# First scan of a two-layer hybrid trunk: outer and score products from split parts, placed behind the state's reading

**Profile.** The page is one execution under the profiler, slowest core; times in us unless marked ns, Lnnn a source line. Parts: engine busy times, 40 slices in busy tenths (PEclk is TensorE's granted clock), DMA queues, the critical chain, the costliest instruction groups (busy, mean ns, idle before and its releaser), DMA issues.

```text
span 1557.1 us, 21463 instructions
## 1 busy us (share of the span) xinstructions
PE 1457.7 (94%) x8514; PEld 1223.7 (79%) x8514; DVE 784.0 (50%) x1012; ACT 429.3 (28%) x911; POOL 375.3 (24%) x304
## 2 busy tenths in 40 slices
PE   6999999984999989999999899999999989999997
PEld 5777879983788779999999888978876667777775
DVE  4224412222444437455556799989933554444431
ACT  4314612102222214333332422212221351111111
POOL 3202023325111112221221211223342352222200
PEclk9999999996999999999999999999999999999998
DMA  5421213436545413445346222235355684555520
GB/s 195 144 75 55 88 61 116 145 121 226 183 168 168 127 57 92 103 109 136 96 113 201 73 81 69 69 96 182 102 202 155 225 252 133 159 151 163 156 82 28
DMA packets 206637, 200.81 MB, mean 129 GB/s; under 512 B 62792, under 2 KB 168792, under 8 KB 206288
## 3 DMA queue, kind: packets, MB, share of 16 engines
q1 hardware_dynamic: 199952, 187.99, 39.7%
q10 hardware_dynamic: 6592, 11.54, 2.7%
HBM read 132.39 MB, written 67.09 MB: 128 GB/s over the span
## 4 chain that ended last, share of the span: by engine, by line
PE 41%; DVE 13%; issue 4%; ACT 3%; SPq 2%; DMA 1%; POOL 0%; ACTq 0%; POOLq 0%; DVEq 0%
PE banks L1821 11%; PE banks L2477 11%; PE banks L1755 9%; DVE gdn L2025 6%; PE banks L2557 2%; PE banks L2525 2%; PE banks L2527 2%; DVE gdn L2022 1%; PE banks L1651 1%; PE banks L1675 1%; PE banks L2536 1%; PE banks L2543 1%; DVE gdn L2030 1%; DMA gdn<-in_gdn_w_out 1%; ACT gdn L1889 1%
## 5 line engine op out<-in xcount | busy, mean ns | idle before, releaser
L1755 PE MATMUL banks<-hn_hi,gdn 128*128 128x352 f32 x1488 | 304.1, 330 | 0.0
L1755 PEld LDWEIGHTS banks<-hn_hi,gdn 128*128 128x128 f32 x1488 | 245.1, 191 | 4.1 <-issue 2.7
L2000 POOL TENSOR_TENSOR gdn<-gdn,gdn 128x1024 fp32r<-128x1024 f32 x31 | 93.6, 3019 | 329.7 <-ACT gdn L1857 329.7
L1821 PE MATMUL banks<-gdn,hn_hi 128*128 128x512 f32 x512 | 162.0, 396 | 0.4 <-DVE gdn L2032 0.4
L2025 DVE SCALAR_TENSOR_TENSOR gdn<-gdn,conv_taps,gdn 128x1040 f32<-128x1040 f32 x96 | 160.1, 1668 | 3.4
L1755 PE MATMUL banks<-hn_lo,gdn 128*128 128x352 f32 x744 | 160.2, 324 | 0.0
L1755 PEld LDWEIGHTS banks<-hn_lo,gdn 128*128 128x128 f32 x744 | 127.4, 190 | 0.0
L677 PE MATMUL ai_p<-ai_whi,hn_hi 128*128 128x512 f32 x288 | 117.1, 406 | 5.1 <-DVE ai_wlo L528 2.1
L1821 PEld LDWEIGHTS banks<-gdn,hn_hi 128*128 128x128 f32 x512 | 95.5, 188 | 26.5 <-issue 2.9
L677 PE MATMUL ai_p<-ai_whi,hn_lo 128*128 128x512 f32 x288 | 115.1, 400 | 0.0
L677 PE MATMUL ai_p<-ai_wlo,hn_hi 128*128 128x512 f32 x288 | 115.0, 399 | 0.0
(11 more groups left out here) (277 smaller groups left out, 2431.5 us busy)
## 6 DMA issues: line engine op xcount, KB each, us to landing
gdn<-in_gdn_w_in SPq DMA_DIRECT2D x32, 512.0 KB, 4.2
ai_st<-in_gla_w_in SPq DMA_DIRECT2D x32, 256.0 KB, 4.8
gdn_kq<-gdn SPq DMA_DIRECT2D x16, 512.0 KB, 3.8
gdn_v<-gdn SPq DMA_DIRECT2D x16, 512.0 KB, 3.4
gdn<-in_gdn_w_in SPq DMA_DIRECT2D x32, 256.0 KB, 4.4
gdn<-gdn_kq SPq DMA_DIRECT2D x16, 512.0 KB, 3.6
gdn<-gdn_ek SPq DMA_DIRECT2D x16, 512.0 KB, 5.1
gdn<-gdn_v SPq DMA_DIRECT2D x32, 256.0 KB, 6.3
```

Source lines behind the costliest of these rows:

```text
L1755: last = pe.matmul(a[:, b, 0:m], w[n % 2][:, kt, :], x[:, kt, PAD + s:PAD + s + m], start=(kt == 0 and e == 0), stop=(kt == KT - 1 and e = ...
L1821: mm = pe.matmul(z_bank(grp * TT + t), x[:, kt, P + t * P:P + (t + 1) * P], z_half(w, p_), start=(kt == 0 and e == 0), stop=(kt == KT - 1 ...
L2000: pool.tensor_tensor(lo[n % 2][:, :, :], st[n % 2][:, :, :], hi[n % 2][:, :, :].bitcast(F32), ALU.subtract).then_inc(S("ni_wlo"), 1)
```

**Timings so far.**

| | before |
|---|---|
| time, median of 3 | 1558.48 us (1558.11 to 1559.36) |
| the profiled execution | 1558.92 us, its span 1557.1 us |
| busy over the span | PE 94%, weight loads 79%, VectorE 50%, ScalarE 28%, GpSimd 24% |
| nine scan steps | first outer product at 361.3 us, last outputs' transposes at 541.6 us |
| outer products in a steady step (L917) | 8 instructions, 1.89 us |
| scores x v in a steady step (L954) | 8 instructions, 1.99 us, started 0.25 to 0.39 us late for VectorE's mask |
| the mask on VectorE (L1071) | 0.72 us |
| the moved norm on VectorE (L1060) | 1.28 us, at 445.63 us in the step shown |
| two evictions of 128x512 on ScalarE (L1103), two low parts on VectorE (L1041) | 1.08 us, 1.29 us |
| gating the output on VectorE (L1081) | 4 instructions, 1.66 us, at 453.77 us in the step shown |
| split of a 128x1024 tile on ScalarE (L800) | 1.06 us |
| output projection's first start (L984) | 390.26 us |

**Computes.**

```python
def gla_chunk_scan(q, k, v, log_a, s0, c):
    q, k, v, log_a = (to_chunks(t, c) for t in (q, k, v, log_a))
    b = jnp.cumsum(log_a, axis=3)
    b_last = b[:, :, :, -1:, :]
    q_in = q * jnp.exp(b)
    k_in = k * jnp.exp(-b)
    k_out = k * jnp.exp(b_last - b)
    a_intra = jnp.where(causal, jnp.einsum('bhnid,bhnjd->bhnij', q_in, k_in), 0.0)
    o_intra = jnp.einsum('bhnij,bhnjv->bhniv', a_intra, v)

    def step(s, inp):
        q_c, k_c, v_c, dec = inp
        o = jnp.einsum('bhid,bhdv->bhiv', q_c, s)
        s = s * dec[..., None] + jnp.einsum('bhid,bhiv->bhdv', k_c, v_c)
        return s, o
...
    # gla_mixer, behind the scan
    o = rms_norm(o, head_norm) * jax.nn.silu(z.astype(f32)).reshape(b, l, GLA_HEADS, GLA_DV)
    return o.reshape(b, l, GLA_V).astype(h.dtype) @ w_out
...
    # reference: h = h + mixer(rms_norm(h, gla_norm)); the next layer starts with its own rms_norm of h
```

**Modification.** In `gla_scan` the outer products and the products of scores and v become three fp32r products each, over high and low parts of `ko`, `v` and the scores. ScalarE makes the high parts of `ko` and `v` for the next step (`high_parts`), right behind this step's squares and after a wait for all five loads of the next tile; GpSimd makes the low parts for the next step (`low_parts`) right behind this step's `rsqrt`, VectorE those of step 0. The scores' high part is ScalarE's, the low part VectorE's. `outer` moves from the start of the step to behind the state's reading. The norm `normed` moves on VectorE from the end of a step to behind the scores' mask in the step after. In the last turn of the queue the residual's load moves behind the loads of the next layer's weights. The high parts lie in a part of the buffers `hn_hi` and `hn_lo`; `low_parts` and `next` are new.

```diff
@@ -817,8 +820,15 @@
+        ko_places = (low.end, LATE + 5152)
         ko = [low.take([P, GH, P]), A.at(LATE + 5152, [P, GH, P])]
+        ko_lo = [A.at(n, [P, GH, P], F32R) for n in ko_places]
+        v_places = (low.end, LATE)
         v = [low.take([P, GH, GDV]), A.at(LATE, [P, GH, GDV])]
+        v_lo = [A.at(n, [P, KT, P], F32R) for n in v_places]
+        seventh = slice((NT - 2) * P, (NT - 1) * P)
+        v_hi, ko_hi, at_hi = T.hn_hi[:, :, seventh], T.hn_lo[:, 0:GH, seventh], T.hn_lo[:, GH:2 * GH, seventh]
+        at_lo = T.hn_lo[:, 0:GH, (NT - 1) * P:TP]
...
@@ -844,6 +854,18 @@
         NLOAD = 5
         W_FIRST, W_REST = range(3), range(3, KT)
 
+        def by_128(x):
+            return x.rearrange("p (a b) -> p a b", b=P)
+
+        def low_parts(eng, s):
+
+            wait(eng, S("as_vhi"), s.t * 2 + 1)
+            eng.tensor_tensor(v_lo[s.j][:, :, :], v[s.j][:, :, :].rearrange("p h (a b) -> p (h a) b", b=P),
+                              v_hi.bitcast(F32), ALU.subtract).then_inc(S("as_vlo"), 1)
+            wait(eng, S("as_vhi"), s.t * 2 + 2)
+            eng.tensor_tensor(ko_lo[s.j][:, :, :], ko[s.j][:, :, :], ko_hi.bitcast(F32), ALU.subtract)\
+               .then_inc(S("as_klo"), 1)
+
         def is_last(s):
 
             return isinstance(s.t, int) and s.t == NT - 1
@@ -893,10 +915,12 @@
             with sp.Fori(0, (NT - 3) // 2) as i:
                 turn(Step(i * 2, 0, i), Step(i * 2 + 2, 0, i + 1))
                 turn(Step(i * 2 + 1, 1, i), Step(i * 2 + 3, 1, i + 1))
-            turn(Step(NT - 3, 0, (NT - 3) // 2), Step(NT - 1, 0, (NT - 1) // 2))
+            load(Step(NT - 1, 0, (NT - 1) // 2))
+            store(Step(NT - 3, 0, (NT - 3) // 2))
             sp.wait_ge(S("as_o"), NT - 1)
             sp.wait_ge(S("as_og"), GH * (NT - 1))
             H.load_weights(sp)
+            load_residual(Step(NT - 1, 0, (NT - 1) // 2))
             store(Step(NT - 2, 1, (NT - 2) // 2))
             sp.wait_ge(S("as_y"), 2 * NT)
             H.load_small(sp)
@@ -913,8 +937,11 @@
             def outer(s):
 
                 wait(pe, S("as_su"), s.t * 4)
+                wait(pe, S("as_klo"), s.t + 1)
                 for h in range(GH):
-                    mm = pe.matmul(pU[:, h, :], ko[s.j][:, h, :], v[s.j][:, h, :], start=True, stop=True)
+                    for e, (k_, v_) in enumerate(((ko_hi, v_hi), (ko_hi, v_lo[s.j]), (ko_lo[s.j], v_hi))):
+                        mm = pe.matmul(by_128(pU[:, h, :]), k_[:, h, :], v_[:, 2 * h:2 * h + 2, :], start=(e == 0),
+                                       stop=(e == 2))
                 mm.then_inc(S("as_u"), 1)
 
             def scores(s):
@@ -937,8 +964,6 @@
 
             def scan(s, has2):
                 arrived(s)
-                if not is_last(s):
-                    outer(s)
                 wait(pe, S("as_otlo"), s.t * 2)
                 if isinstance(s.t, int) and s.t == 0:
                     pe.wait_ge(S("as_init"), 2)
@@ -949,10 +974,14 @@
                     mm = pe.matmul(pO[:, h, :], qk[s.j][:, h, 2, :], St[:, h, :], start=(h % 2 == 0), stop=False,
                               skip_group_check=True)
                 mm.then_inc(S("as_inter"), 1)
-                wait(pe, S("as_at"), s.t + 1)
+                if not is_last(s):
+                    outer(s)
+                wait(pe, S("as_vlo"), s.t + 1)
+                wait(pe, S("as_atlo"), s.t + 1)
                 for h in range(GH):
-                    mm = pe.matmul(pO[:, h, :], at[:, h, :], v[s.j][:, h, :], start=False, stop=True,
-                                   skip_group_check=True)
+                    for e, (a_, v_) in enumerate(((at_hi, v_hi), (at_hi, v_lo[s.j]), (at_lo, v_hi))):
+                        mm = pe.matmul(by_128(pO[:, h, :]), a_[:, h, :], v_[:, 2 * h:2 * h + 2, :], start=False,
+                                       stop=(e == 2), skip_group_check=True)
                 mm.then_inc(S("as_o"), 1)
                 if has2:
                     norm_out(s.back().back(), s)
@@ -1068,8 +1097,14 @@
                 waits_apart(dve, T.dve_carrier,
                             (S("as_a"), s.t + 1),
                             (S("as_o"), s.t))
+                if isinstance(s.t, int) and s.t == 0:
+                    low_parts(dve, s)
                 dve.copy_predicated(at[:, :, :], bc(T.causal.bitcast(I32), [P, GH, P]), pA[:, :, :])\
                    .then_inc(S("as_at"), 1)
+                wait(dve, S("as_athi"), s.t + 1)
+                dve.tensor_tensor(at_lo[:, :, :], at[:, :, :], at_hi.bitcast(F32), ALU.subtract).then_inc(S("as_atlo"), 1)
+                if has2:
+                    normed(s.back().back())
                 if not is_last(s):
                     update(s)
                 if has2:
@@ -1083,10 +1118,9 @@
                 if has1:
                     residual(s.back())
                 low(lambda b: oT_lo[:, 4 * b:4 * b + 4, :], lambda b: oT_hi[:, 4 * b:4 * b + 4, :], s.t, "ot", "ot")
-                if has1:
-                    normed(s.back())
 
             def tail(s):
+                normed(s.back())
                 norm_low(s.back())
                 residual(s)
                 normed(s)
@@ -1095,6 +1129,13 @@
 
         @block.scalar
         def _(act):
+            def high_parts(s):
+                wait(act, S("as_in%d" % s.j), s.n * (16 * NLOAD) + 16 * NLOAD)
+                wait(act, S("as_o"), s.t)
+                act.activation(v_hi, v[s.j][:, :, :].rearrange("p h (a b) -> p (h a) b", b=P), ACT.Copy)\
+                   .then_inc(S("as_vhi"), 1)
+                act.activation(ko_hi, ko[s.j][:, :, :], ACT.Copy).then_inc(S("as_vhi"), 1)
+            high_parts(Step(0, 0, 0))
             w_hi(act, W_FIRST)
 
             def high(dst, s, name):
@@ -1113,12 +1154,17 @@
                 act.activation(hn[:, :], hres[s.j][:, :], ACT.Square, accum_out=ss2[:, :]).then_inc(S("as_ss2"), 1)
 
             def body(s, has1, has2):
+                wait(act, S("as_at"), s.t + 1)
+                wait(act, S("as_o"), s.t)
+                act.activation(at_hi, at[:, :, :], ACT.Copy).then_inc(S("as_athi"), 1)
                 wait(act, S("as_o"), s.t + 1)
                 wait(act, S("as_mean"), s.t)
                 for h in range(GH):
                     wait(act, S("as_ss"), s.t * 4 + h)
                     act.activation(og[:, h, :], pO[:, h, :], ACT.Square, accum_out=ss[:, h:h + 1])\
                        .then_inc(S("as_ss"), 1)
+                if not is_last(s):
+                    high_parts(s.next())
                 if has2:
                     norm_high(s.back().back())
                 wait(act, S("as_y"), s.t * 2)
@@ -1155,6 +1201,8 @@
 
             def body(s, has1, has2):
                 rsqrt(rs, ss, GDV, s.t, (S("as_ss"), s.t * 4 + 4), "as_mean", "as_rs", (S("as_og"), s.t * 4))
+                if not is_last(s):
+                    low_parts(pool, s.next())
                 if has1:
                     rs_h1(s.back())
                 else:
```

More of the change, by code:

```diff
@@ L769, in back, with next @@
         return Step(self.t - 1, 1 - self.j, self.n if self.j else self.n - 1)
+    def next(self):
+        return Step(self.t + 1, 1 - self.j, self.n + 1 if self.j else self.n)
 def over_steps(eng, body, tail, between=None):
```

**Forecast.** The prediction took TensorE to bound the kernel, busy about 19.6 of a scan step's 20.0 us. It summed 1558.5 + 15 (six steady steps) + 10 (start) = 1583.5 us, predicting 1583 us, range 1569 to 1594.

**Outcome.** The kernel now needs 3.1% more time.

The changed kernel takes 1606.76 us (median; 1603.15 to 1609.44) against 1558.92 us (the median of four, the profiled execution among them): 1.0306 times, 95% interval 1.0289 to 1.0323, 48 us slower. The profiled execution took 1603.15 us, its span is 1601.4 us against 1557.1, and TensorE's busy time rose to 1469.2 us from 1457.7.

What follows compares the result with a forecast made beforehand.

Steps and rivals of the forecast that it cites:

- the steady steps: Scan's six steady steps: period 22.5 us where a step takes 20.0, +2.5 each, +15 us in all.
- the start: Scan's start: GpSimd's next-step low parts precede the weights' last five; first projection near 399 not 390, with lower clock +10 us.
- the chain through the loads: Steady step: moved norm ends about 2.2 us later, delaying residual's load, next tile's loads, ScalarE and gated output; period 22.5 us.
- the time of z: Steady step: z, the last load, landing 6.1 us after issue, becomes about 13.5 us after the scores' end.
- the wait that outer used to cover: Between the outputs' transposes' end and the scores: 1.8 us stand empty; net about +0.7 us a step.
- The products' saving: Outer and scores' products, three fp32r products instead of two fp32 instructions: about 0.3 us shorter each.

**Why the prediction was wrong.**

It forecast slower and 1583 us (range 1569 to 1594); measured were 1606.76 us. The direction and the main mechanism held. What failed is the sum: it had +15 us for the steady steps where +23.1 were measured, +10 for the start where it was +12.9, and nothing for the last step, which gave +5.4. Outside the scan the changed kernel's span is 2.9 us longer, and its median is 3.6 us above the profiled execution; together that is about the 23 us between forecast and measurement.

**The main cause.** The changed kernel is 48 us slower mainly because ScalarE, which works in order, takes its new work ahead of what TensorE needs next, and that new work waits for loads. With only ScalarE's order (and who makes the second tile's low parts) mended in three places, and all products still split, the kernel took 1571.61 us instead of 1606.76: 35 of the 48 us. The one swap in the steady steps, the norm's eviction ahead of the next tile's high parts, gave 24 us by itself (1582.39 us). The Trainium skill, page "PSUM — Partial Sum Buffer", section "Engine vs sequencer instructions", calls the queues of ScalarE, VectorE and GpSimd strict FIFO; the traces agree, with ScalarE idle 7.57 us for the load of z while the norm's eviction stood ready behind it.

**Right: the chain through the loads.** The prediction had the moved norm delay the residual's load, this the next tile's loads, and ScalarE's wait for them the gated output, for a step of 22.5 us instead of 20.0. The steps took 22.9 to 24.8 us. Putting the norm back alone brought the kernel to 1590.98 us, 16 us less, which confirms that link.

**Mis-sized: the steady steps, +15 forecast, +23.1 measured.** Two sizes in the step were too small. The first is the time of z. The forecast had it there for ScalarE 13.5 us after the scores' end; in the six steps it was 13.5 to 15.1 us, 14.2 in the mean (14.4 in the step shown, 504.58 less 490.14), which is 4.4 of the missing 8.1 us. The prediction's own figures give 14.4 and not 13.5: z issued at 451.51, 6.1 us to its landing, 2.2 us for the later norm, less 445.4 for the scores' end. The second is the clock, some 3.5 us on the path from scores to scores; the term had none in the steady steps, but the granted clock over them was 0.93 instead of 1.00. Behind 1.9 to 3.5 us of idle TensorE ahead of the transposes and 1.4 to 1.6 more ahead of the scores, in four steps, TensorE ran at the lower of its two levels (1.2 GHz, not 2.4; granted 0.50 from 512.5 to 515.9 us), and the scores took 1.12 us instead of 0.69, the state's reading in the step shown 3.78 instead of 1.99. In the steps with at most 0.25 us idle ahead of the transposes the scores took 0.69 us. The Trainium skill, page "TensorE: Matmul & The Clock Gate", section "HAM oscillation — how this bites in real kernels", tells of the same pattern, a loop whose waits for loads let each next round start cold; the trace agrees in part, with 1.12 us for the scores behind the longer waits only. With the idle time ahead of the transposes gone, by ScalarE's one swap, the clock was back at 1.00, a step took 20.4 us and the six steps 122.6 us instead of 143.0.

**Right in place, wrong in cause: the start, +10 forecast, +12.9 measured.** The prediction blamed GpSimd's low parts, made ahead of the last low parts of the output weights. GpSimd did end at 397.96 us instead of about 390, but the first projection started at 401.36 us, and with those low parts given to VectorE it moved only to 399.36 us, 40.9 us after the first product of the scan instead of 41.7 (before, 28.9). ScalarE's high part of step 1's scores stood behind the last two high parts of the weights, whose loads came late, at 392 and 394 us, since ScalarE had begun the ones before at 384.06 us, behind its wait for the second tile, and not at 377.42 us as before. With that order mended too, the first projection started at 395.24 us, 34.6 us after the first product, and there it waited for GpSimd.

**Missing: the last step, +5.4.** ScalarE splits the next layer's weights ahead of the last step's body. Before, the scores' products needed nothing of ScalarE and ran on; now they need its high part, and TensorE stood idle 2.37 us there, and the granted clock over the step was 0.83. With the last scores' high part ahead of those weights the step took 17.9 us, as before the change (18.0). The step that was missed: every product that gains an operand from an engine also gains whatever stands ahead in that engine's order.

**Right: the wait that outer used to cover, but no repair by itself.** The prediction had 1.8 us a step empty ahead of the scores; 1.57 us were measured. Moving outer back in front alone gave 1611.85 us, no gain: outer then stood ahead of the scores, from whose end the loads' chain runs, and TensorE waited 3.75 us for the gated output.

**The products' saving** was forecast as about 0.6 us a step for both; start to start, outer went from 1.82 to 1.59 us and the scores' products from 1.83 to 1.44, together 0.6. It is real, but the split adds 0.63 us on ScalarE and 0.69 on VectorE, with their handovers, between the mask and the scores' products. With ScalarE's order mended and outer and the norm put back to their old places, the kernel took 1589.06 us: 15 us more than before the change are at the start, where outer in front waits for its low parts, and 8 us in the steady steps, where TensorE waited up to 1.96 us for the scores' low part (before, 0.4 for the mask), with the norm ahead of the mask and the split's two operations behind it. None of the six edited kernels came below 1567 us.

**Still open.** With ScalarE's waits out of the way 13 us remain: by starts, 7.0 at the start, 4.4 in the steady steps, nothing in the last step. No run took these apart, nor the 4.5 us by which the part behind the scan is longer in the changed kernel's span (1601.4 less 582.2 us against 1557.1 less 542.4), while its scan began 1.6 us earlier. Whether the shorter products can gain anything is open too: ScalarE's order mended with outer in front, and the norm left where the change put it, was not run; in the changed kernel with outer alone in front the scores' products waited 0.53 us.

**What to carry to other kernels.**

When an operand is split on another engine, read that engine's order at the place where the new work goes: what stands ahead of it and waits, and what urgent work it will stand ahead of itself. Work that prepares the next tile belongs behind everything that the present tile still needs, above all when it starts with a wait for a load. Count the split's hops as latency between producer and consumer too; a product that gets 0.4 us shorter can cost more if its operand comes two handovers later.

**What the runs showed of the hardware.**

VectorE's subtractions with both inputs in SBUF became 2.5 to 4 times as long while GpSimd subtracted. In the run in which VectorE made the second tile's low parts, the first (128x1024) began at 382.82 us, just before GpSimd, and took 1.22 us; the next (128x512) overlapped GpSimd's row and took 2.84 us, where the same line's size takes 0.69 us in a steady step.

```profile
382.82 1.22 DVE L863 TENSOR_TENSOR gdn<-gdn,hn_hi 128x1024 fp32r<-128x1024 f32 x1
383.95 2.84 DVE L866 TENSOR_TENSOR gdn<-gdn,hn_lo 128x512 fp32r<-128x512 f32 x1
```

```profile
383.08 12.89 POOL L809 TENSOR_TENSOR gdn<-gdn,gdn 128x1024 fp32r<-128x1024 f32 x5 [11.18 <-ACT gdn L803]
```

In the changed kernel the low part of step 1's scores took 2.69 us instead of 0.69, on TensorE's path and beside GpSimd's row from 386.30 to 397.96 us, and in the kernel with outer and the norm put back the 128x1024 subtraction took 3.01 us:

```profile
395.82 2.69 DVE L1105 TENSOR_TENSOR hn_lo<-gdn,hn_lo 128x512 fp32r<-128x512 f32 x1 [7.90 <-ACT hn_lo L1159]
```

```profile
382.74 3.01 DVE L863 TENSOR_TENSOR gdn<-gdn,hn_hi 128x1024 fp32r<-128x1024 f32 x1 [3.02 <-ACT hn_hi L1134]
```

The Trainium skill, page "SBUF — State Buffer", section "SBUF: two separate sides", says that a VectorE operation with two SBUF inputs and a GpSimd operation that reads SBUF exclude each other for a whole instruction; the measured 2.84 us agree with that, lying below the 3.3 us that one whole GpSimd instruction (12.89 us for five, 2.6 each) and the operation's own 0.69 come to. Two of VectorE's subtractions from PSUM (L1070) took 1.29 us, beside GpSimd's work (483.35 us in the changed kernel) and without it (487.65 us).
